# Softmax normalisation moved from each block of probabilities to each finished pair of heads, with the inverted sums transposed on VectorE and spread through DRAM

### What is the reference?

```python
def windowed_gqa(q, k, v, sink):            # even: 12 query heads, 4 key heads, head width 64
    ...
    s = jnp.where(valid[None, :, None, None], s, -jnp.inf)
    m = jnp.maximum(jnp.max(s, axis=-1, keepdims=True), sk)
    p = jnp.exp(s - m)
    denom = jnp.sum(p, axis=-1, keepdims=True) + jnp.exp(sk - m)
    o = jnp.einsum('bnhgqk,bnkhd->bnqhgd', (p / denom).astype(v.dtype), vw)

def blocked_attention(q, k, v, scale):      # mix2, twice: 8 grouped heads (ya) and 8 latent heads (yb)
    ...
        sc = jnp.einsum('bqhgd,bkhd->bhgqk', qblk, k).astype(jnp.float32) * scale
        p = jax.nn.softmax(sc, axis=-1).astype(v.dtype)
        return jnp.einsum('bhgqk,bkhd->bqhgd', p, v)

def token_mixer(...):
    ...
    merged = g_a * (ya @ w_branch_a) + g_b * (yb @ w_branch_b)
    return merged @ w_o
```

### What does the change do?

GpSimd no longer multiplies probabilities; TensorE turns them as ScalarE wrote them. VectorE writes the inverted sums of a pair's four units into eight columns of a 128x32 tile and, after the fourth, transposes that tile in blocks of 32x32. The queue of SyncE stores the eight rows of each of the four blocks to DRAM (four stores), waits for them, and loads them back in two loads, one row of 512 inverted sums spread over the 64 partitions of each head. VectorE multiplies the finished bank by this tile into SBUF (`raw`), which frees the bank; ScalarE then rounds `raw` to `hi`, and GpSimd (VectorE for the last pair of a mixer) subtracts to get `lo`. The diff, without the declarations of SBUF overlays:

```diff
@@ -204,6 +204,10 @@
         red = sb("red", [P, 4, 12])
         tok = sb("tok", [P, 4, 6])
         sb("fill", [P, 48])
+        inverse = sb("inverse", [P, 2, 32])
+        inverse_t = sb("inverse_t", [P, 2, 32])
+        norm_a = sb("norm_a", [P, S])
+        inverse_rows = nc.dram_tensor("inverse_rows", (2, 8, P), F32, kind="Internal").ap()
         sqsum = sb("sqsum", [P, S])
         tmp = sb("tmp", [P, 2, S])
         g_lo, = over("work", ("g_lo", [P, CONV_T, S], F32R))
@@ -298,7 +306,8 @@
         tables_loaded, odd_loaded = sem("tables_loaded"), sem("odd_loaded")
         pooled, pool_rounded, pool_split = sem("pooled"), sem("pool_rounded"), sem("pool_split")
         scores_ready, rowmax_ready, probs_ready = sem("scores_ready"), sem("rowmax_ready"), sem("probs_ready")
-        sums_inverted, probs_scaled = sem("sums_inverted"), sem("probs_scaled")
+        sums_turned, head_normed = sem("sums_turned"), sem("head_normed")
+        inverse_stored, inverse_spread = ([sem(f"{n}{i}") for i in range(2)] for n in ("inverse_stored", "inverse_spread"))
         turned_a, turned_b, copied_a, copied_b = sem("turned_a"), sem("turned_b"), sem("copied_a"), sem("copied_b")
         attended, head_rounded, head_split = sem("attended"), sem("head_rounded"), sem("head_split")
         a_ready, glu_done, xbc_done, z_done = sem("a_ready"), sem("glu_done"), sem("xbc_done"), sem("z_done")
@@ -1277,7 +1286,7 @@
                         mm.then_inc(scores_ready, 1)
                 if 0 <= s - BEHIND < n:
                     u, g = units[s - BEHIND], c.units + s - BEHIND
-                    pe.wait_ge(probs_scaled, g + 1)
+                    pe.wait_ge(probs_ready, g + 1)
                     if u["rows"]:
                         if g:
                             pe.wait_ge(copied_a, g)
@@ -1315,7 +1324,7 @@
                     pe.wait_ge(copied_b, g + 1)
                     hd = c.heads + u["head"]
                     if u["n"] == 0 and hd >= 2:
-                        pe.wait_ge(head_split, hd - 1)
+                        pe.wait_ge(head_normed, hd - 1)
                     if s - BEHIND - 1 in ready:
                         pe.wait_ge(*ready[s - BEHIND - 1])
                     many = u["keys"] // P
@@ -1342,8 +1351,6 @@
                     u, g = units[s], c.units + s
                     r = red[:, g % 4, :]
                     dve.wait_ge(scores_ready, g + 1)
-                    if g >= 4:
-                        dve.wait_ge(probs_scaled, g - 3)
                     ch.link(dve.reduce_max(r[:, 0:2], scores[g % 2][:, :, 0:u["keys"]], mybir.AxisListType.X))
                     if u["nsink"] is not None:
                         ch.link(dve.scalar_tensor_tensor(out=r[:, 2:4], in0=r[:, 0:2], scalar=-u["scale"], in1=u["nsink"],
@@ -1360,7 +1367,14 @@
                     dve.wait_ge(probs_ready, g + 1)
                     if u["nsink"] is not None:
                         ch.link(dve.tensor_tensor(r[:, 4:6], r[:, 4:6], r[:, 6:8], ALU.add))
-                    dve.reciprocal(r[:, 8:10], r[:, 4:6]).then_inc(sums_inverted, 1)
+                    hd = c.heads + u["head"]
+                    if u["n"] == 0 and hd >= 2:
+                        dve.wait_ge(inverse_stored[hd % 2], 64 * (hd // 2))
+                    if hd < 2:
+                        dve.wait_ge(pool_made, 3)
+                    ch.link(dve.reciprocal(inverse[:, hd % 2, 0:8].rearrange("p (a n) -> p a n", n=4)[:, :, u["n"]], r[:, 4:6]))
+                    if u["n"] == 3:
+                        dve.transpose(inverse_t[:, hd % 2, :], inverse[:, hd % 2, :]).then_inc(sums_turned, 1)
                 if 0 <= s - BEHIND < n:
                     u, g = units[s - BEHIND], c.units + s - BEHIND
                     dve.wait_ge(turned_b, g + 1)
@@ -1370,13 +1384,17 @@
                 e = s - BEHIND - 2
                 if 0 <= e < n and units[e]["n"] == 3:
                     u, hd = units[e], c.heads + units[e]["head"]
-                    dve.wait_ge(head_rounded, hd + 1)
-                    dve.tensor_tensor(u["lo"], bank[HEADS[hd % 2]][:], u["hi"].bitcast(F32), ALU.subtract)\
-                       .then_inc(head_split, 1)
+                    dve.wait_ge(attended, c.units + e + 1)
+                    dve.wait_ge(inverse_spread[hd % 2], 32 * (hd // 2 + 1))
+                    dve.tensor_tensor(u["raw"], bank[HEADS[hd % 2]][:], u["norm"], ALU.mult).then_inc(head_normed, 1)
+                    if e == n - 1:
+                        dve.wait_ge(head_split, hd)
+                        dve.wait_ge(head_rounded, hd + 1)
+                        dve.tensor_tensor(u["lo"], u["raw"], u["hi"].bitcast(F32), ALU.subtract).then_inc(head_split, 1)
 
         def attend_act(act, c, units, turned, extra=()):
             n = len(units)
-            for s in range(n + BEHIND + 2):
+            for s in range(n + BEHIND + 3):
                 if 0 <= s - BEHIND < n:
                     u, g = units[s - BEHIND], c.units + s - BEHIND
                     act.wait_ge(turned_a, g + 1)
@@ -1399,22 +1417,44 @@
                     ins.then_inc(probs_ready, 1)
                 if s in extra:
                     extra[s]()
-                e = s - BEHIND - 1
+                e = s - BEHIND - 2
                 if 0 <= e < n and units[e]["n"] == 3:
-                    u, g, hd = units[e], c.units + e, c.heads + units[e]["head"]
-                    act.wait_ge(attended, g + 1)
-                    act.activation(u["hi"], bank[HEADS[hd % 2]][:], ACT.Copy).then_inc(head_rounded, 1)
+                    u, hd = units[e], c.heads + units[e]["head"]
+                    act.wait_ge(head_normed, hd + 1)
+                    act.activation(u["hi"], u["raw"], ACT.Copy).then_inc(head_rounded, 1)
 
         def attend_pool(pool, c, units, extra=()):
 
-            for s, u in enumerate(units):
-                g = c.units + s
+            for s in range(len(units) + BEHIND + 1):
                 if s in extra:
                     extra[s]()
-                pool.wait_ge(sums_inverted, g + 1)
-                p = pbuf[:, g % 4, :, 0:u["keys"]]
-                pool.tensor_tensor(p, p, red[:, g % 4, 8:10].unsqueeze(2).broadcast_to([P, 2, u["keys"]]), ALU.mult)\
-                    .then_inc(probs_scaled, 1)
+                e = s - BEHIND - 2
+                if 0 <= e < len(units) - 1 and units[e]["n"] == 3:
+                    u, hd = units[e], c.heads + units[e]["head"]
+                    pool.wait_ge(head_rounded, hd + 1)
+                    pool.tensor_tensor(u["lo"], u["raw"], u["hi"].bitcast(F32), ALU.subtract).then_inc(head_split, 1)
+
+        def attend_sp(sp, c, units):
+
+            for u in units:
+                if u["n"] != 3:
+                    continue
+                hd = c.heads + u["head"]
+                h, nth = hd % 2, hd // 2 + 1
+                sp.wait_ge(sums_turned, hd + 1)
+                if nth > 1:
+                    sp.wait_ge(inverse_spread[h], 32 * (nth - 1))
+                for b in range(4):
+                    sp.dma_start(inverse_rows[h, :, 32 * b:32 * (b + 1)], inverse_t[32 * b:32 * b + 8, h, :])\
+                      .then_inc(inverse_stored[h], 16)
+                sp.wait_ge(inverse_stored[h], 64 * nth)
+                if hd:
+                    sp.wait_ge(head_normed, hd - u["apart"])
+                if u["ropes"]:
+                    sp.wait_ge(rope_split, len(ROPES) * (c.at("tables") + 1))
+                for side in range(2):
+                    sp.dma_start(u["norm"][side * HD:(side + 1) * HD, :], inverse_rows[h].rearrange("(a n) q -> a (n q)", a=2)[side:side + 1, :].to_broadcast([HD, S]))\
+                      .then_inc(inverse_spread[h], 16)
 
         def attend_end(c, units):
             c.units += len(units)
@@ -1437,7 +1477,8 @@
                         keys=(hi - lo + 1) * P, scale=HD ** -0.5, col=None, n=n, nsink=e_nsink[:, j, :],
                         masks=[((m - lo) * P, mask) for m, mask in ((n - 1, 0), (n + 1, 1)) if lo <= m <= hi],
                         v=[[e_v[:, keys, m * P + half.start:m * P + half.stop] for m in range(lo, hi + 1)] for half in halves],
-                        hi=m_hi[:, 2 + j, :], lo=m_lo[:, 2 + j, :]))
+                        ropes=0, norm=norm_a[:], apart=0,
+                        hi=m_hi[:, 2 + j, :], lo=m_lo[:, 2 + j, :], raw=m_raw[:, 2 + j, :]))
             return units
 
         even_turned = [tmp, e_u[:, :, 0:S]]
@@ -1454,6 +1495,8 @@
             for j in range(20):
                 if j == RING - 1:
                     tables()
+                if j == 12 + RING:
+                    attend_sp(sp, c, even_units())
                 load(sp, c.blocks + j, t["ev_in"][j] if j < 12 else t["ev_out"][j - 12])
                 i = j - RING
                 if 2 <= i < 10:
@@ -2238,7 +2281,7 @@
                          opens=True, closes=True, joint=None, head=j, rows=True,
                          keys=S, col=8 * j + 2 * n, n=n, nsink=None, masks=[],
```

(18 more changed lines are left out.)

### What does the profiler show before the change?

The page is one execution under the profiler, slowest core; times in us unless marked ns, Lnnn a source line. Parts: engine busy times, 40 slices in busy tenths (PEclk is TensorE's granted clock), DMA queues, the critical chain, the costliest instruction groups (busy, mean ns, idle before and its releaser), DMA issues.

```text
span 3389.6 us, 47920 instructions
## 1 busy us (share of the span) xinstructions
PE 3334.5 (98%) x18368; PEld 2740.6 (81%) x18368; DVE 2094.2 (62%) x2991; ACT 1541.7 (45%) x2418; POOL 2007.8 (59%) x2336
## 2 busy tenths in 40 slices
PE   9999999999999999999999999999999999999999
PEld 8888868888888888758888886788788877888887
DVE  5556776644764477876645678326766685238667
ACT  4334554333533355575333547434444566334444
POOL 6555655555655557754665558555655676546664
PEclk9999999999999999999999999999999999999999
DMA  5223303233232412202332220123222210332321
GB/s 175 81 86 120 104 26 120 80 112 112 81 106 87 136 61 94 84 2 85 125 112 100 81 87 23 61 90 125 100 100 87 92 60 14 98 114 88 111 100 62
DMA packets 89267, 303.42 MB, mean 90 GB/s; under 512 B 10448, under 2 KB 15056, under 8 KB 88656
## 3 DMA queue, kind: packets, MB, share of 16 engines
q1 hardware_dynamic: 86928, 298.27, 26.0%
q10 hardware_dynamic: 2112, 2.10, 0.2%
HBM read 296.13 MB, written 2.10 MB: 88 GB/s over the span
## 4 chain that ended last, share of the span: by engine, by line
PE 44%; DVE 10%; issue 2%; POOL 1%; ACT 1%; DMA 0%; DVEq 0%; ACTq 0%; POOLq 0%
PE bank L426 8%; PE bank L427 8%; PE bank L428 8%; PE bank L983 3%; PE bank L985 3%; PE bank L984 3%; PE bank L1324 1%; DVE red L1347 1%; PE scores L1270 1%; PE bank L2437 1%; PE bank L1289 1%; PE bank L2438 1%; PE bank L2439 1%; POOL extra_lo L415 1%; DVE sqsum L584 1%
## 5 line engine op out<-in xcount | busy, mean ns | idle before, releaser
L415 POOL TENSOR_TENSOR w_lo<-w_raw,w_hi 128x256 fp32r<-128x256 f32 x1754 | 1380.2, 822 | 1048.8 <-ACT w_hi L388 798.4
L426 PE MATMUL bank<-xh,w_hi 128*128 128x512 f32 x2544 | 994.2, 391 | 4.1 <-issue 1.5
L428 PE MATMUL bank<-xh,w_lo 128*128 128x512 f32 x2544 | 988.6, 389 | 0.0
L427 PE MATMUL bank<-xl,w_hi 128*128 128x512 f32 x2544 | 988.4, 389 | 0.0
L388 ACT ACTIVATE w_hi<-w_raw 128x1024 fp32r<-128x1024 f32 (+2 forms) x485 | 498.9, 1039 | 672.4 <-DMA w_raw<-in_ffn_up 272.1
L426 PEld LDWEIGHTS bank<-xh,w_hi 128*128 128x128 f32 x2544 | 477.8, 188 | 103.8 <-issue 3.2
L428 PEld LDWEIGHTS bank<-xh,w_lo 128*128 128x128 f32 x2544 | 477.6, 188 | 99.8
L427 PEld LDWEIGHTS bank<-xl,w_hi 128*128 128x128 f32 x2544 | 477.9, 188 | 96.7 <-issue 0.5
L1106 DVE TENSOR_TENSOR y_tok<-y_tok,bank 128x512 f32<-128x512 f32 x232 | 157.5, 685 | 224.0 <-PE bank L985 224.0
L415 POOL TENSOR_TENSOR extra_lo<-extra_raw,w_hi 128x256 fp32r<-128x256 f32 x208 | 187.1, 932 | 138.9 <-ACT w_hi L388 119.4
L1140 DVE TENSOR_TENSOR work<-bank,sqsum 128x512 f32<-128x512 f32 x88 | 60.7, 690 | 268.1 <-PE bank L428 268.1
(11 more groups left out here) (460 smaller groups left out, 6170.9 us busy)
## 6 DMA issues: line engine op xcount, KB each, us to landing
w_raw<-in_ffn_up SPq DMA_DIRECT2D x176, 512.0 KB, 3.5
w_raw<-in_b_ffn_up SPq DMA_DIRECT2D x64, 512.0 KB, 3.6
extra_raw<-in_ffn_down SPq DMA_DIRECT2D x52, 512.0 KB, 4.5
w_raw<-in_b_gates SPq DMA_DIRECT2D x48, 512.0 KB, 3.5
extra_raw<-in_b_ffn_down SPq DMA_DIRECT2D x40, 512.0 KB, 4.6
w_raw<-in_od_in SPq DMA_DIRECT2D x33, 512.0 KB, 3.6
w_raw<-in_b_in SPq DMA_DIRECT2D x24, 512.0 KB, 3.8
w_raw<-in_ffn_down SPq DMA_DIRECT2D x20, 512.0 KB, 3.5
```

What stands on the lines that cost most here:

```text
L415: ins = pool.tensor_tensor(lo_of(g, part), raw_of(g, part), hi_of(g, part).bitcast(F32), ALU.subtract)
L426: pe.matmul(out, wh, hi, start=first, stop=False)
L427: pe.matmul(out, wh, lo, start=False, stop=False)
L428: return pe.matmul(out, wl, hi, start=False, stop=last)
```

### How long did it take before?

| what | value |
|---|---|
| time, median of 3 | 3390.3 us (3389.56 to 3391.41) |
| profiled execution, its own time | 3391.45 us |
| span of its trace | 3389.6 us |
| busy: PE / PEld | 3334.5 us (98%) / 2740.6 us (81%) |
| busy: VectorE (DVE) | 2094.2 us (62%) |
| busy: GpSimd (POOL) | 2007.8 us (59%) |
| busy: ScalarE (ACT) | 1541.7 us (45%) |
| mean granted clock of TensorE | 0.998 of full speed |
| DMA | 303.42 MB, mean 90 GB/s |

### What happened to the run time?

The kernel needs nearly the same time, 0.31% more.

The changed kernel takes 3401.7 us (median; 3400.6 to 3405.1) against 3390.7 us of the kernel before, measured beside it: a ratio of 1.0031, 95% interval 1.0021 to 1.0041, or 11.0 us. The span of the profiled execution grew from 3389.6 to 3401.5 us.

The account below looks back on a forecast made before the run. The prediction took the engines' fixed orders and TensorE to set attention's pace. About 3 us removed and 3 us added on VectorE, the DRAM trip hidden, summed to about zero: 3389 us, 3380 to 3397 us 8 times in 10.

Parts of the forecast that it names:

- GpSimd has slack, so its multiplies are worth 1.2 us: Attention: GpSimd does not end the waits; removing 88 multiplies shows mainly as one 0.6 us TensorE wait, twice: -1.2 us.
- VectorE no longer waits for ScalarE's rounding: Finished pairs: VectorE's multiply replaces its subtraction without awaiting rounding; pairs other than the last-but-one may give 1 us in all.
- VectorE's extras cost 3 us, half of them exposed: VectorE's chain between reduction and turn: completed reciprocals and one small transpose a pair, half exposed, add 3 us.
- The two terms: VectorE's additions: 0.1 us on 32 latent units of two mixers, and 22 transposes of about 0.16 us, each half exposed.
- TensorE's pause at the last-but-one pair shrinks: Second mix2 attention: TensorE's 1.47 us wait, released right after the multiply, gets an estimated 0.8 us shorter.
- The trip through DRAM is hidden: Inverted sums: two successive transfers, 6 to 7 us with issue, hidden behind four steps of over 2.2 us before the multiply.
- The strongest way to the other side: DRAM trip over 9 us stalls VectorE 1 to 2 us for most of 22 pairs; about 3415 us; chance of slower 0.16.

### Why was the prediction wrong: two engines share more than a queue?

**The main cause, measured.** The change is slower by 11.0 us (0.31%) because what it adds to VectorE's chain is more than what it takes off it. Taking GpSimd's 88 multiplies out of the kernel before gave 7.1 us (ratio 0.9979). Against that stand two costs. Making VectorE wait behind 66 of its reciprocals and transpose 22 tiles costs 8.8 us (the changed kernel without them: 1.0005 instead of 1.0031). GpSimd's subtraction of a finished pair costs 7.5 us by when it starts (started after the next unit's row maxima: 1.0009). The prediction had 3 us for the first and nothing for the second. Taken away together they give 14.2 us (0.9989), so they overlap by about 2 us, and -7.1 + 14.2 = 7.1 us of the 11.0 us are accounted for by runs. What is left stands also between two runs: with both costs taken out the kernel takes 3388.8 us, against 3385.3 us with no normalisation at all, 3.5 us. One part of it is in the traces: at the end of the even mixer TensorE waits 1.29 us for GpSimd's subtraction of the last-but-one pair, in every kernel with the change, and not at all in the two with the old order. 0.9 us of that is seen as delay. No run tests it alone, and none divides the rest among the multiplies of the pairs, the transfers and the longer end of a mixer.

**"GpSimd has slack, so its multiplies are worth 1.2 us": wrong, 7.1 us.** The prediction looked for waits on GpSimd and found one of 0.6 us in each mix2 mixer, which did go. But the multiplies did harm without a semaphore as well: 37 small instructions of VectorE end with a multiply and are 8.8 us longer together than elsewhere. That these stalls are most of the 7.1 us is read from the trace and not shown by a run of its own. The trace before has VectorE's small instructions at 0.16 us where GpSimd is idle and at up to 1.29 us where a GpSimd instruction with SBUF inputs was already running; the long ones end when that one ends (a multiply from 2065.86 to 2067.75, VectorE's instruction on two numbers a partition from 2066.66 to 2067.77). No list of waits shows that, since the time is booked as VectorE's busy time. The trace shows at once which instructions are held: tensor by tensor with both inputs in SBUF, scalar-tensor-tensor and tensor-scalar. Never held are the reductions, copies and subtractions that read a PSUM bank, and the reciprocals (0.15 to 0.17 us with GpSimd busy or not). Of the 22 transposes only two ran beside GpSimd, so they show little. The Trainium skill, SBUF — State Buffer, section "Who interferes with whom", says that VectorE with two SBUF inputs, or in a mode that reads through both ports, shares a port with GpSimd, and that whichever starts first keeps it for its whole instruction; the durations here agree with that, but none of them shows the port or the mode itself, which the tensor-scalar instruction, with one input in SBUF, would have to be in.

**What the prediction did not have: the subtraction moved to GpSimd runs into VectorE.** It counted only that VectorE no longer waits for ScalarE's rounding, and put the subtraction on GpSimd at nothing. Before, VectorE subtracted from the PSUM bank, which nothing holds. After, GpSimd subtracts for 1.27 us out of SBUF, and the release by ScalarE's rounding puts its start just ahead of one of VectorE's small instructions on the next row maxima (0.16 us in the even mixer, 0.29 to 0.43 us in the mix2 mixers), at twelve of the 19 pairs that GpSimd subtracts: VectorE took 1.12 us for a 0.16 us instruction at 457.9, 467.7, 477.5 and 487.3 us of the even mixer, and the delay grew by 0.7 us at each. ScalarE's exponentials, VectorE's copy and TensorE's turns all stand behind that instruction. Twelve such stalls, 10.1 us in all, cost 7.5 us of the kernel's time. Starting the same instruction later, when VectorE had gone on to read PSUM, removed all twelve; at one such place in the even mixer it started 1.48 us behind VectorE's reduction instead of 0.83 us.

**"VectorE's extras cost 3 us, half of them exposed": the mechanism right, the size wrong, 8.8 us.** (The two terms, 1.6 and 1.8 us, make 3.4.) The wait behind a reciprocal was taken at 0.1 us and measured 0.12 us (copy 0.20 instead of 0.08 us after the reciprocal). It was counted for the latent units only and by half. In fact it hit the even and grouped units as well: with the wait behind 66 reciprocals dropped and the transposes kept, the kernel took 5.4 us less (1.0015), 68% of 66 x 0.12 us. The transposes, 0.21 us each and with a wait of their own in front, cost the other 3.4 us by difference; the prediction had half of 22 x 0.16 us. TensorE is busy 98% of the span, and yet in the mixers a delay of VectorE passes through to it, as it turns the next block only when the copy of the last has left the bank: its waits for those copies went from 6.3 to 11.1 us in the first mix2 mixer.

**"TensorE's pause at the last-but-one pair shrinks": right for the second mix2 mixer, the other way in the even one.** At the end of the second mix2 mixer the gate product waited 1.47 us before and 0.84 us after, 0.63 us less where 0.8 us was forecast. At the end of the even mixer TensorE needs the low part of that pair and not only its bank, and there it waited 1.29 us where it had not waited before.

**"The trip through DRAM is hidden": right.** Four small stores and two loads took 5.7 to 6.6 us from the transpose to the last landing in 17 of 22 pairs and 7.5 to 9.0 us in the other five; 6 to 7 us were forecast. None of the 22 multiplies waited for a load, though one load landed only 0.2 us ahead of its multiply. The stalls were also not the queue's doing, though a load's issue stood beside one of them (467.94 us): in the kernel with the later subtraction the loads are issued at the same point of the unit, and the 0.16 us instructions stay 0.16 us.

**The strongest way to the other side** was named as a late trip that stalls VectorE. The time did end on that side, by two other ways, of which one was in the sum, too small.

**The clock.** In the odd mixer the changed kernel lost 2.4 us in a stretch where the granted clock was 0.96 on average instead of 1.00. The kernel before had such a stretch at 2755 to 2775 us (0.91), where the changed one had 1.00 and gained 1.6 us. Counted over the whole span these stretches leave under 1 us between the two executions, and their places vary from run to run, so the loss is not put down to them.

### What carries over to other kernels?

Before moving elementwise work to an engine "with slack", read the durations of the neighbour's smallest instructions, not only the waits: an instruction on two numbers that takes 1.1 us instead of 0.16 us, and ends together with one on GpSimd, is a wait in disguise. If two such engines must both read SBUF, release the long one by the event behind which the other turns to PSUM; that is a semaphore wait and no work, and it was worth 7.5 us here. On an engine that is on the chain, count each wait for its own result at every place where it stands, and give one only where the next instruction reads it.

### What did the runs show of the hardware that was not expected?

- A GpSimd instruction on 128x512 numbers (1.27 us) holds a VectorE instruction on 128x2 numbers for nearly its whole length: 1.12 us instead of 0.16 us, when it starts 0.16 us ahead. It does not hold VectorE's subtraction or multiply with one input in PSUM (the subtraction took 0.67 to 0.69 us before in the 18 cases of 22 with GpSimd busy, and 0.69 us in the other four; with GpSimd's subtraction started later, two multiplies ran beside GpSimd and took 0.68 us).
- A wait of VectorE for its own reciprocal moves the next instruction, a copy out of PSUM, from 0.08 to 0.20 us after its start. The Trainium skill, VectorE: DVE Perf Modes, section "The DRAIN you can't avoid", reports copies for which a semaphore after each cost nothing; behind a reciprocal on 128x2 numbers the runs here measure 0.12 us, and with 66 such waits dropped the kernel took 5.4 us less.
- A VectorE transpose of 128x32 numbers in blocks of 32x32 takes 0.21 us, all 22 times.
